# Feed-forward first halves computed with the weights stationary, high and low features streamed in one product

**Profiler page.** One profiled execution on the slowest core, in us unless ns is written; L12 is line 12 of the kernel. 1 busy time (PEld: TensorE's weight loads), 2 busy tenths in 40 slices (PEclk: granted clock), 3 DMA queues, 4 the chain that ended last, 5 costly groups with the idle time before them and its releaser, 6 DMA issues.

```text
span 2684.5 us, 47893 instructions
## 1 busy us (share of the span) xinstructions
PE 2575.2 (96%) x19443; PEld 2141.5 (80%) x19443; DVE 1685.4 (63%) x1913; ACT 1360.2 (51%) x1603; POOL 80.6 (3%) x113
## 2 busy tenths in 40 slices
PE   8999888999999999989999999998999999998998
PEld 6888567887888887567878888757998998876996
DVE  5546646765545546657665555687776876455774
ACT  5434434635435444434545445475764764465663
POOL 0002000000000002001000000000000000011000
PEclk9999999999999999999999999999999999989999
DMA  5447743544454449554545544402545444533453
GB/s 215 190 180 250 261 152 128 204 171 174 188 204 169 181 182 321 192 172 147 197 175 190 193 179 174 172 1 110 191 186 204 170 186 174 197 117 108 157 187 126
DMA packets 77710, 474.82 MB, mean 177 GB/s; under 512 B 9359, under 2 KB 13565, under 8 KB 27249
## 3 DMA queue, kind: packets, MB, share of 16 engines
q1 hardware_dynamic: 64656, 437.42, 44.3%
q0 software_dynamic: 8288, 30.93, 3.4%
q10 hardware_dynamic: 4608, 4.20, 0.6%
HBM read 463.81 MB, written 2.13 MB: 174 GB/s over the span
## 4 chain that ended last, share of the span: by engine, by line
PE 84%; DVE 6%; DMA 4%; ACT 4%; issue 1%; DVEq 1%; ACTq 0%; POOL 0%; SPq 0%; POOLq 0%
PE ACC L481 76%; PE MM L481 3%; DMA raw<-wstream 2%; PE TP L619 2%; PE TP L481 2%; DVE w_lo L1719 2%; ACT w_hi L1202 1%; DMA ADW<-wada 1%; PE TP L1021 1%; ACT XX L1358 1%; DVE ST L2256 0%; DVE TM L2019 0%; DVE PR L2268 0%; DMA COL<-cols 0%; PE TP L822 0%
## 5 line engine op out<-in xcount | busy, mean ns | idle before, releaser
L1719 DVE TENSOR_TENSOR w_lo<-raw,w_hi 128x2048 fp32r<-128x2048 f32 (+2 forms) x371 | 835.8, 2273 | 358.1 <-ACT w_hi L1202 343.2
L1202 ACT ACTIVATE w_hi<-raw 128x2048 fp32r<-128x2048 f32 (+2 forms) x371 | 698.9, 1903 | 412.8 <-DMA raw<-wstream 334.2
L481 PE MATMUL ACC<-w_hi,HA_hi 128*128 128x512 f32 (+2 forms) x1504 | 590.2, 393 | 8.2 <-DVE HA_lo L1791 6.3
L481 PE MATMUL ACC<-w_hi,HA_lo 128*128 128x512 f32 (+2 forms) x1504 | 584.4, 390 | 0.1
L481 PE MATMUL ACC<-w_lo,HA_hi 128*128 128x512 f32 (+2 forms) x1504 | 376.1, 388 | 0.0
L481 PEld LDWEIGHTS ACC<-w_hi,HA_hi 128*128 128x128 f32 x1504 | 283.9, 189 | 67.6 <-issue 10.5
L481 PEld LDWEIGHTS ACC<-w_hi,HA_lo 128*128 128x128 f32 x1504 | 284.0, 189 | 56.3 <-issue 0.3
L481 PEld LDWEIGHTS ACC<-w_lo,HA_hi 128*128 128x128 f32 x1504 | 281.2, 188 | 58.0
L481 PE MATMUL ACC<-HA_hi,w_hi 128*128 128x256 f32 x1056 | 257.2, 284 | 0.0
L481 PE MATMUL ACC<-HA_lo,w_hi 128*128 128x256 f32 x1056 | 256.9, 283 | 0.0
L481 PE MATMUL ACC<-w_hi,FT_hi 128*128 128x512 f32 x616 | 241.3, 392 | 0.0
(11 more groups left out here) (347 smaller groups left out, 3244.5 us busy)
## 6 DMA issues: line engine op xcount, KB each, us to landing
raw<-wstream SPq DMA_DIRECT2D x367, 1024.0 KB, 4.9
ADW<-wada SPq DMA_DIRECT2D x56, 512.0 KB, 3.8
ADW<-wada SPq DMA_DIRECT2D x20, 1024.0 KB, 14.6
BC<-vecs POOLq DMA_DIRECT2D x14, 512.0 KB, 5.8
BIAS<-toe ACTq DMA_DIRECT2D x32, 128.0 KB, 2.8
BC<-mod_scr POOLq DMA_DIRECT2D x6, 512.0 KB, 5.1
MU<-mus POOLq DMA_DIRECT2D x2, 1280.0 KB, 11.8
WA<-lora POOLq DMA_DIRECT2D x2, 1024.0 KB, 10.2
```

What stands on the lines that cost most here:

```text
L481: return pe.matmul(*a, skip_group_check=True, **k)
L1202: act.activation(w_hi[:, s, 0:w], unit[:, 0:w], ACT.Copy).then_inc(sem["hi_ready"], 1)
L1719: dve.tensor_tensor(w_lo[:, s, 0:w], unit[:, 0:w], w_hi[:, s, 0:w].bitcast(F32), ALU.subtract).then_inc(sem["lo_ready"], 1)
```

**Old kernel.**

| | us |
|---|---|
| median of 3 runs | 2687.6 (2685.32 to 2689.28) |
| the profiled execution | 2686.26 |
| its span | 2684.5 |
| PE busy | 2575.2 (96% of the span) |
| DVE busy | 1685.4 (63%) |
| ACT busy | 1360.2 (51%) |
| DMA | 474.82 MB, mean 177 GB/s |

**Reference program.**

```python
def swiglu_ffn(h, w_gu, w_down):
    gate, up = jnp.split(h @ w_gu, 2, axis=-1)
    return (jax.nn.silu(gate) * up) @ w_down
...
    for layer in range(DEPTH):                       # DEPTH = 2
        h = rms_norm(x, ffn1_norm[layer])
        x = x + 0.5 * swiglu_ffn(h, ffn1_w_gu[layer], ffn1_w_down[layer])
        h = rms_norm(x, mix_norm[layer])
        ...                                          # the mixer
        h = rms_norm(x, ffn2_norm[layer])
        x = x + 0.5 * swiglu_ffn(h, ffn2_w_gu[layer], ffn2_w_down[layer])
```

**Patch.**

- **PE.** The first half goes by units, not blocks (`across`): unit u holds 256 columns of w_gu for all eight feature tiles, gate and up in turn. Two 128-column pieces of it are stationary for each feature tile. `across_hi` streams high and low features in one matmul of 512 columns (2 x 256, taken from the two parts of the new tile `HA`) into 512 columns of a PSUM bank; `across_lo` streams the high features past w_lo, 256 columns, added to the second half of the bank. One unit is 16 matmuls of 128 x 512 and 16 of 128 x 256. There are no transposes of HID.
- The first two units run interleaved (`across(2, ...)`): the first four feature tiles of both, then `row_rates(0)` (`between`), then the last four of both. Both accumulators are waited for at the start.
- **ACT.** `low_half` copies columns 256 to 511 of both banks; SiLU runs on the finished gate; `hidden` copies FT_hi.
- **DVE.** It makes DIAG after the row factor, copies RB, and for each unit adds the two halves and multiplies by RB (`scaled`), for up also by the gate; then FT_lo.
- Weights of w_gu are laid out in another way on the host (`_units_across`); the volume is the same.

```diff
-        HA_hi, HA_lo = sb("HA_hi", [P, KT, T], F32R), sb("HA_lo", [P, KT, T], F32R)
+        HA = sb("HA", [P, 2, KT, T], F32R)
+        HA_hi, HA_lo = HA[:, 0, :, :], HA[:, 1, :, :]
...
+            def across_hi(u, b, tiles):
+                for k in tiles:
+                    for m in range(2):
+                        mm(ACC[b % 2][:, m, :].rearrange("p (a n) -> p a n", a=2),
+                           w_hi[:, u % SPLIT, 256 * k + P * m:256 * k + P * m + P], HA[:, :, k, :],
+                           start=k == 0, stop=False)
+
+            def across_lo(u, b, tiles):
+                for k in tiles:
+                    for m in range(2):
+                        last = mm(ACC[b % 2][:, m, T:2 * T],
+                                  w_lo[:, u % SPLIT, 256 * k + P * m:256 * k + P * m + P], HA_hi[:, k, :],
+                                  start=False, stop=k == KT - 1)
+                return last
+
+            def across(n=1, mid=None, between=None):
+
+                for i in range(n):
+                    pe.wait_ge(sem[f"acc_free{(st['b'] + i) % 2}"], c.next(f"acc_free{(st['b'] + i) % 2}"))
+                ready = [c.next("lo_ready") for _ in range(n)]
+                for h in range(n):
+                    if h and between:
+                        between()
+                    for i in range(n):
+                        tiles = range(KT // n * h, KT // n * h + KT // n)
+                        if h == 0:
+                            pe.wait_ge(sem["hi_ready"], ready[i])
+                        if n > 1 and i == 0:
+                            for g in range(2):
+                                if g and h == 0 and mid:
+                                    mid()
+                                need_features(1)
+                                across_hi(st["u"], st["b"], tiles[2 * g:2 * g + 2])
+                        else:
+                            across_hi(st["u"] + i, st["b"] + i, tiles)
+                        if h == 0:
+                            pe.wait_ge(sem["lo_ready"], ready[i])
+                        last = across_lo(st["u"] + i, st["b"] + i, tiles)
+                        if h == n - 1:
+                            last.then_inc(sem["unit_done"], 1)
+                st["u"] += n
+                st["b"] += n
+
             def swiglu(after=True):
-                block_wide(HA_hi, HA_lo, fresh=True, mid=lambda: raw_half(1))
-                with c.loop(5, {"lo_ready": 4, "acc_free0": 1, "acc_free1": 1, "hid_ready": 2, "tp_free0": 1, "tp_free1": 1}):
-                    for b in (1, 2):
-                        block_wide(HA_hi, HA_lo)
-                        hidden(b - 1)
+                across(2, mid=lambda: raw_half(1), between=lambda: row_rates(0))
+                with c.loop(5, {"lo_ready": 4, "acc_free0": 2, "acc_free1": 2}):
+                    for b in range(4):
+                        across()
                 d = down((lambda: raw_half(0)) if after else None)
                 next(d)
-                hidden(10)
...
+                with e.loop(5, {"land0": 32, "land1": 32, "g_ready": 2, "hv_ready": 2}) as i:
+                    for b in range(2):
+                        low_half(HID[:, b % 2, :, :])
+                        split(1)
                         gate(b)
+                        low_half(hidden_of(b))
+                        split(1)
+                        hidden(b, FT_hi[:, bass.ds(i * 4 + 2 * b, 2), :])
...
             def swiglu(gain, residual=None, last=False):
                 raw_features(gain, residual)
                 if not residual:
                     split(2)
...
+                for t in range(NT):
+                    ts(DIAG[:, t, :], ident(), RN[:, t:t + 1], None, ALU.mult)
+                dve.drain().then_inc(sem["diag_ready"], 1)
+                dve.wait_ge(sem["rb_ready"], c.next("rb_ready"))
+                dve.tensor_copy(RB[:, 0, :], M[0][:, 0:T])
...
+                def scaled(dst):
+
+                    dve.wait_ge(sem["half_copied"], c.next("half_copied"))
+                    e.pos += 1
+                    acc = e.pair()
+                    tt(dst, acc[:, :, 0:T], dst, ALU.add).then_inc(e.acc_free(), 1)
+                    dve.drain()
+                    return tt(dst, dst, rate, ALU.mult)
...
+                with e.loop(5, {"hi_ready": 4, "half_copied": 4, "sil_ready": 2, "hi_feat": 2}) as i:
+                    for b in range(2):
+                        gate(b)
+                        split(1)
+                        up(b)
+                        split(1)
+                        f = bass.ds(i * 4 + 2 * b, 2)
+                        hidden(b, FT_lo[:, f, :], FT_hi[:, f, :])
```

More of the change, by code:

```diff
@@ L330, in build @@
                  "o_ready", "o_copied", "o_free", "sc_free", "bias0", "bias1", "bias2", "bias_ready",
-                 "bias_free", "win_land", "u_copy", "cv_ready", "cv_conv", "sg_ready", "hv_ready", "out_ready",
+                 "bias_free", "win_land", "u_copy", "g_ready", "half_copied", "cv_ready", "cv_conv", "sg_ready", "hv_ready", "out_ready",
                  "out_land", "half_ready"]
@@ L390, in turn_column, with hidden_of @@
             return 16 * s + 8 * q + hp
+        def hidden_of(b):
+            return TF[:, b % 2, :].rearrange("p (a n) -> p a n", a=2)
         def ident(n=P):
@@ L1287, in swiglu, with low_half, hidden @@
                     split(2)
+                def low_half(dst):
+                    act.wait_ge(sem["unit_done"], e.reached(1))
+                    act.activation(dst, e.pair()[:, :, T:2 * T], ACT.Copy).then_inc(sem["half_copied"], 1)
                 def gate(b):
[L1290 to L1297, removed]
+                    act.wait_ge(sem["g_ready"], c.next("g_ready"))
+                    act.activation(HID[:, b % 2, :, :], HID[:, b % 2, :, :], ACT.Silu).then_inc(sem["sil_ready"], 1)
+                def hidden(b, dst):
+                    act.wait_ge(sem["hv_ready"], c.next("hv_ready"))
+                    act.activation(dst, hidden_of(b), ACT.Copy).then_inc(sem["hi_feat"], 1)
                 if last:
                     row_squares(1, XN[:, 0, :])
-                with e.loop(5, {"land0": 32, "land1": 32, "tp_ready": 2}) as i:
-                    for b in (1, 2):
+                with e.loop(5, {"land0": 32, "land1": 32, "g_ready": 2, "hv_ready": 2}) as i:
+                    for b in range(2):
+                        low_half(HID[:, b % 2, :, :])
+                        split(1)
                         gate(b)
-                        feature_hi(FT_hi[:, bass.ds(i * 4 + 2 * (b - 1), 2), :])
-                        split(2)
-                feature_hi(FT_hi[:, 20:22, :])
+                        low_half(hidden_of(b))
+                        split(1)
+                        hidden(b, FT_hi[:, bass.ds(i * 4 + 2 * b, 2), :])
+                low_half(HID[:, 0, :, :])
+                split(1)
+                gate(10)
+                low_half(hidden_of(10))
+                split(1)
+                hidden(10, FT_hi[:, 20:22, :])
                 if last:
@@ L1834, in swiglu, with gate, up, hidden @@
                     row_rates(1)
[L1835 to L1841, removed]
+                dve.drain()
+                rate = RB[:, 0, :].unsqueeze(1).broadcast_to([P, 2, T])
+                def scaled(dst):
[3 more added lines that the diff above has]
+                    tt(dst, acc[:, :, 0:T], dst, ALU.add).then_inc(e.acc_free(), 1)
+                    dve.drain()
+                    return tt(dst, dst, rate, ALU.mult)
+                def gate(b):
+                    scaled(HID[:, b % 2, :, :]).then_inc(sem["g_ready"], 1)
+                def up(b):
+                    scaled(hidden_of(b))
+                    dve.drain()
+                    dve.wait_ge(sem["sil_ready"], c.next("sil_ready"))
+                    tt(hidden_of(b), hidden_of(b), HID[:, b % 2, :, :], ALU.mult).then_inc(sem["hv_ready"], 1)
+                def hidden(b, dst, dst_hi):
+                    dve.wait_ge(sem["hi_feat"], c.next("hi_feat"))
+                    tt(dst, hidden_of(b), dst_hi.bitcast(F32), ALU.subtract).then_inc(sem["feat_ready"], 1)
+                    dve.drain()
+                with e.loop(5, {"hi_ready": 4, "half_copied": 4, "sil_ready": 2, "hi_feat": 2}) as i:
+                    for b in range(2):
+                        gate(b)
+                        split(1)
+                        up(b)
+                        split(1)
+                        f = bass.ds(i * 4 + 2 * b, 2)
+                        hidden(b, FT_lo[:, f, :], FT_hi[:, f, :])
+                gate(10)
+                split(1)
+                up(10)
+                split(1)
+                hidden(10, FT_lo[:, 20:22, :], FT_hi[:, 20:22, :])
                 if last:
@@ L2666, in _units_wide, with _units_across @@
     return w.reshape(KT, P, 3, UNIT).transpose(2, 0, 1, 3).reshape(3 * KT, P, UNIT)
+def _units_across(w):
```

(1 more changed line is left out.)

7 lines of the change are left out of this document (2 added, 5 removed).

**Outcome.** Change in run time: +1.0%.

The changed kernel took 2721.5 us (median of 4 runs, 2715.6 to 2723.6) beside 2688.4 us for the kernel before on the same chip (2685.3 to 2690.6): 1.0103 times as long, 95% interval 1.0082 to 1.0124. (The quotient of the two medians is 1.0123; a ratio in this text is an estimate with its own interval, and it can differ from the quotient of the medians by 0.2%.) The forecast was 2712, the range 2698 to 2733. In the experiments single executions took 3208 to 6446 us; the ratios leave these out.

What follows compares the result with a forecast made beforehand. PE's own matmuls were taken to bound the kernel, three quarters of the span. Starts 28.5 + clock 9.0 - loop gain 12.8 = +24.7 us on 2686.3 gives 2711.0, with the median 1.3 higher 2712; range 2698 to 2733.

Steps and rivals of the forecast that it cites:

- The loop's gain: Steady feed-forward blocks: 0.27 us gained a block, 10.8 us over forty, plus 1.9 us for block 10's transposes; 12.8 us.
- costly-operand rival: Joint 512-column stream from two places costs like two of 256: 19 us more, 2731 us; chance 14%.
- the rival of a slow DVE: Steady blocks: DVE can't keep up, its block takes 12 us, 40 us more, 2750 us; chance 5%.
- the rival of the narrow streams: 256-column streams come at the Trainium skill page's spacing: 7 us better than forecast, 2705 us; chance 3%.
- The wait: Four layer starts: PE waits for row factor and DIAG, losing 5.4, 7.0, 7.0 and 9.1 us, 28.5 in sum.
- the first rival: Layer starts: the wait is short, units 0 and 1 bound by PE's arrival; 11 us faster, 2677 us; chance 10%.
- The product with DIAG: Layer starts, between the halves of units 0 and 1: two small matmuls of 0.275 us that overlap, 0.30 us.
- The clock: After the new waits at layer starts: low clock costs 2.5 us for each of three, 1.5 for the short one; 9.0 us.
- ACT and DVE in the steady blocks: Steady blocks: DVE's little over 9 us and ACT's 6.4 fit in 11.1 us, accumulators come free in time; cost nothing.

Runs made afterwards that it cites:

- run with two streams: Changed kernel with the joint 512-column stream cut into two of 256 with the same weights: 2733.7 us, ratio to the kernel before 1.0171.
- DIAG first: Changed kernel with only DVE's order altered, row factor and DIAG ahead of the two units of w_lo: 2706.6 us, ratio to the kernel before 1.0081.
- the reordered start: Changed kernel with DVE, ACT and PE work at layer starts reordered, one w_lo unit before the row factor, one after DIAG: 2691.0 us, ratio to before 0.9994.
- The run without the factor in this order: Reordered changed kernel without the first halves' row factor, DIAG, its product and wait (ones in RB): 2695.6 us, ratio to the kernel before 1.0010.
- the run without the factor: Changed kernel without the first halves' row factor, DIAG, its product and PE's wait (ones in RB): 2709.3 us, ratio to the kernel before 1.0081.

**Why the prediction was right.**

**The loop's gain.** Forecast 0.27 us a block, from 0.2265 and 0.120 us a stream. Measured 11.36 - 11.14 = 0.22, since the joint stream takes 0.229. With 1.9 us for the last transposes that is about 11 us, not 12.8. The prediction put the joint operand at nothing; its 0.0025 us are some 3 us over 1408 matmuls. The costly-operand rival fell by the run with two streams. The loop is free of waits, so the rival of a slow DVE fell too, and the short streams are 1.91 / 16 = 0.119 us apart, not 0.109, so the rival of the narrow streams fell as well.

**The wait.** Forecast idle times 9.0, 7.1, 4.6 and 7.3 us; measured 8.5, 6.5, 4.2 and 7.1. The reason, the row factor and DIAG behind two units of w_lo, was shown by moving only those (DIAG first), and the price by putting the wait alone in the old kernel. The sum for the first rival has a slip, 1406.5 + 5.85 = 1412.4 and not 1412.8, which changes nothing in the forecast. The product with DIAG was too small in the sum: I took two matmuls of 0.3 us together, but the earlier trace rows have 24 records for six such products, two for each matmul. The four took 0.6 us at the full clock and 1.2 at the low one.

**The clock.** Forecast 9.0 us. Low clock at the four starts: 10.2, 6.7, 3.4 and 6.7 us, 27 in all. It costs half of the part in which PE worked, 15.4 / 2 = 7.7 us, of which 1.7 at the second start was there before; so about 6 us are new. Right in kind, too large by 3 us. From the product with DIAG to unit 2 PE took 7.9, 8.5, 7.5 and 7.6 us, 8.2 more than four times the 5.85 of the forecast: the clock and the larger product together stand about where the 9.0 stood.

**The sum.** The starts lost 35.5 us where the forecast has 28.5 + 9.0 = 37.5, and the rest of the layers gained 11 where it has 12.8. The mechanism is right, and each term to 3 us or so; that the sum is right to 0.2 us (24.5 against 24.7) is luck, since the two errors cancel.

**The part outside the layers.** The forecast had nothing there. Of the 33 us between the medians, some 8 lie outside the layers if the layers lose 24.5 in every execution, and the forecast of 2712 missed the 2721.5 by about as much. The mean clock of the two profiles is 0.987 and 0.980; less what lies in the layers, some 66 us of low clock are outside them before and some 80 in the changed kernel. Half of the difference, 6 to 7 us of the 10.6, is an estimate of what that costs; the rest is longer waits of PE. The three executions of the old form have rests of 1963 to 1975 us, the nine of the new form 1966 to 1983. In one stretch, from the product with DIAG at 1611.49 us before to the one at 1864.74, the old form took 252.3 to 253.5 us, eight executions of the new form 255.4 to 258.2 and the ninth 252.0. There the time goes with the granted clock: 0.98 to 0.99 in the old form, 0.95 to 0.97 in the eight and 0.99 in the ninth. Why it was low for longer in the new form, and whether anything but chance is in it, stays open.

**What I hadn't seen.** The sum for the "faster" rival assumed that without the wait for the factor PE would run on: 11 us faster. Its own experiment gave 2709 us. The second wait, for an accumulator that used to be needed 11 us later, stood hidden behind the first one. Under "ACT and DVE in the steady blocks" I checked that an accumulator comes free in time, with numbers of the loop; at a start DVE and ACT have the squares, the row factor and the extra units of w_lo ahead of the first addition. The steady check doesn't hold there.

The best version found, the reordered start, is level with the kernel before. The loop's 11 us are real in the loop (the third layer takes 185.7 us against 186.7), but 9 of them go at the starts. By an estimate from the profiles, PE's idle time there is 5 us more than before and the four products take 4 x 0.6 = 2.4 us; two units take 0.26 us more than a block without its transposes, 1 us in the four. The run without the factor in this order shows that these don't simply add up: without the products, the waits grew.

**What to carry to other kernels.**

A change that is cheaper in the steady loop can need a value sooner at the loop's start. Look for what the new order reads first, find what stands ahead of its producer on each in-order engine, and price that; here it was three times the gain. When a wait is the cost, ask what PE would wait for next if it were gone, and move both, or an experiment that removes one will show little. Test a suspected wait by putting it alone in the old kernel.

**What the runs showed of the hardware.**

- One matmul of 512 columns taken from two places, 256 each, starts 0.229 us after the one before it, a plain one 0.2265 us, two of 256 columns 0.240 us.
- In the changed kernel, waits of PE of 4.2 to 8.5 us came with 3.4 to 10.2 us of low clock, counted as above, which began before the wait was over, and waits of 1.4 to 1.8 us at the second accumulator came with none. A wait of 3.0 us in the second layer of the run without the factor came with low clock too (granted clock 0.72 over 12 us, that is 6.7 us of it). In between it varies from one execution to the next: in the kernel before, the second layer's wait of 1.97 us was followed by 3.4 us of low clock, and the same wait in its second execution, 1.90 us, by none.
- The same program differs by 11 us outside its four dense layers from one execution to the next, by low clock and by waits of PE, while these layers repeat in the sum to about 1 us.
